# Gating, recurrence and state in pairs of tiles, with the changes of merge, weight loads and tail beside it

## The chip, the cores and the metric

The kernel runs on the 8 cores of one Trainium2 chip. Core c takes half of one of the four sequences: 2048 rows (the half c mod 2), with the 2048 rows ahead of it as a halo. All cores run the same program and exchange nothing. The time is that of the slowest core, in microseconds (us) on the device; the median of three runs is given.

Engines: TensorE (PE) multiplies matrices, VectorE (DVE) and ScalarE (ACT) work on tiles, GpSimd (POOL) does a few of them and issues weight DMAs, SyncE (SP) issues the other DMAs. Each runs its own list in order and waits on semaphores (`s_...` counted by engines, `d_...` by DMAs).

## What is computed

```
proj = x @ w_in + b_in            # q, k, v, g_attn, u_lru, g_lru, merge gates
attn = dilated band attention in three head groups, combined, * silu(g_attn)
u = conv4(u_lru)
r = sigmoid(u @ Wr + br);  i = sigmoid(u @ Wi + bi)      # block diagonal
a = exp(-8 * r * softplus(-lam));  m = sqrt(1 - a * a)
h_t = a_t * h_(t-1) + m_t * i_t * u_t                     # scan over positions
y_a = attn @ w_attn_proj;  y_b = (h * silu(g_lru)) @ w_lru_proj
out = (sig(gA) * y_a + sig(gB) * y_b) @ w_out + b_out
y = layer_norm(2**0.25 * x + out)
```

## The kernel before

Everything lies with channels on the 128 partitions and positions along the free dimension; a tile is 128 channels by 512 positions. The program has three stages: attention (with its projections), recurrence, merge with output.

**Recurrence.** 8 channel tiles (`ch`) by two halves (`hf`: 0 the halo, 1 the core's own rows) are 16 units of four tiles. One loop over `step` runs on PE, ACT and DVE alike, 76 steps; tile `t` is at another place of the pipeline in each step. In step s:
- PE: gates of tile s-3 (L652 into `pX` or `pY`, L655 into `pS`), in every second step a z tile (the projection of the output gate, eight matmuls of the helper L511), the convolution of tile s-1 (L672, four matmuls), the projection of tile s (L511, eight matmuls). The last three share four PSUM banks in turn.
- ACT: tanh of both gates of tile s-3 (L813, L817), the two exps (L821, L822) to `As` and `Ms`; in step 4v+6 the square root over the unit's 2048 positions (L827), which needs another function table; in z steps a copy and a tanh (L834, L835).
- DVE: the z product of the step before (L974); the product with the output gate (L984, half 1 only); for tile s-7 the multiply by the input gate (L995) and the scan (L1012), which from a unit's first tile on wait for its square root; the gate product of tile s-3 (L1022, to `ICs`); the convolution's bias of tile s-1 (L1031, to `Ct`); the evacuation of projection s (L1056 in half 0, L1059 in half 1). The state is in `Ht`, two buffers of 512.

The order within a step is written out; DVE's is zz, tail, main, gate product, bias, evacuation. `Ct` has three buffers, `thr` one, `thi` two.

**End of attention.** Each of four quarters of a pair of heads goes through gather (SP), reciprocal (L907, DVE), write and spread (SP), and two products (L914, L917, DVE), at points set by `ends`; the last ones lie in the first steps of the recurrence.

**Merge.** 32 tiles (four column blocks of eight): gates A and B (L511), y_a (L723, 4 matmuls), y_b (L733, 8 matmuls); ACT two tanh (L844, L846); DVE two products and a sum. From the second block on PE does the output of one 128-row group in every second tile (L696), and DVE residual (L1066), moments (L1074, L1079), and the normalising in two operations (L1090, L1094); POOL raises to -1/2 (L1210). Rows 11 to 15 are left when the tiles are done. The weights go over the recurrence's buffers: `WAP` over `As[0]`, `WLP` over `Ms[0]` and `ICs[0]`, `WO` over `As[1]` and `Ms[1]`. POOL issues them (L1197, L1199 after the 60th scan, L1202 after the 64th).

## Time and profile before

| what | value |
|---|---|
| median of 3 runs | 1228.2 us (1227.17 to 1233.23) |
| the profiled execution's own time | 1230.89 us |
| its span, slowest core (core 1) | 1229.3 us |
| spans of the eight cores | 1211.6 to 1229.3 us |
| mean granted clock of core 1 | 0.941 |
| busy: PE, DVE, ACT, POOL | 1014.8, 844.2, 553.7, 389.4 us |

The span is that of one core between its first and last instruction; the execution's own time has some 1.6 us around it. Busy is the time in which an engine executes something, summed over stages with different limits, so the share of the whole span says little about any one of them. A granted clock of 1.00 is 2.4 GHz for TensorE, 0.50 is 1.2 GHz.

### The profile page before, as it was taken

The numbers are of one execution on the slowest core, as the hardware profiler recorded it, in microseconds if no ns is written. First come the engines' busy times: TensorE is split into PE (matmuls) and PEld (weight loads), VectorE is DVE, ScalarE is ACT, GpSimd is POOL, SyncE is SP. The second block draws the span as 40 slices with busy tenths as digits, with TensorE's granted clock in tenths as the row PEclk, the third lists the DMA queues.
The fourth block names the chain that finished last, engine by engine and source line by source line (L and its number), as shares of the span: only waits on it lengthen the run. The fifth ranks groups of instructions, "written<-read, shape, count | busy, mean of one in ns | idle before, by whom it ended". The sixth has DMA issues, their size and how long they took to land.

```text
span 1229.3 us, 23797 instructions; the slowest of 8 cores (1211.6 to 1229.3 us)
## 1 busy us (share of the span) xinstructions
PE 1014.8 (83%) x7520; PEld 533.6 (43%) x7520; DVE 844.2 (69%) x1126; ACT 553.7 (45%) x716; POOL 389.4 (32%) x435
## 2 busy tenths in 40 slices
PE   3598899797989899887777787887872999999981
PEld 1255565375547545555233333333330444444430
DVE  1347567767776776865479998989894336666676
ACT  2224433442443453442288989888982211111100
POOL 3238646764666765865000000000023000000011
PEclk9889989998999999996899999999996999999996
DMA  9993213321231214222101011100089400111121
GB/s 152 191 181 84 56 36 72 81 44 39 65 90 38 66 38 94 62 54 36 35 9 18 1 18 18 18 3 15 2 138 181 110 1 35 69 70 69 69 103 69
DMA packets 57961, 77.71 MB, mean 63 GB/s; under 512 B 12400, under 2 KB 37232, under 8 KB 57840
## 3 DMA queue, kind: packets, MB, share of 16 engines
q0 software_dynamic: 22000, 33.10, 17.6%
q1 hardware_dynamic: 35840, 43.09, 11.1%
q8 instruction: 64, 1.05, 0.3%
q14 instruction: 57, 0.47, 0.1%
HBM read 85.40 MB, written 8.45 MB: 76 GB/s over the span
## 4 chain that ended last, share of the span: by engine, by line
PE 49%; issue 13%; DVE 12%; DMA 11%; ACT 5%; POOL 4%; SPq 3%; DVEq 1%; another core or an unknown queue 0%; POOLq 0%; ACTq 0%
PE pA L511 15%; PE pA L608 5%; DMA s_XT<-xT 4%; PE pB L511 4%; PE pT L511 3%; DMA s_arena<-s_arena 3%; DVE s_arena L891 3%; PE pY L733 2%; PE pSS L733 2%; PE pT L608 2%; PE pB L608 2%; DMA s_arena<-wlp 2%; ACT L813 2%; PE pT L696 2%; PE pB L696 2%
## 5 line engine op out<-in xcount | busy, mean ns | idle before, releaser
L511 PE MATMUL pA<-s_XT,s_wbf 128*128 128x512 bf16 x928 | 226.7, 391 | 39.0 <-DMA s_XT<-xT 28.7
L891 DVE TENSOR_TENSOR s_arena<-s_arena 128x512 bf16<-128x512 f32 x120 | 160.9, 1344 | 60.1 <-POOL s_arena L1153 51.5
L1153 POOL TENSOR_TENSOR s_arena<-s_arena 128x512 f32<-128x512 bf16 x120 | 160.3, 1345 | 111.1 <-DMA s_arena<-s_arena 109.5
L511 PEld LDWEIGHTS pA<-s_XT,s_wbf 128*128 128x128 bf16 x928 | 89.4, 100 | 151.8 <-issue 55.9
L1161 POOL TENSOR_SCALAR_AFFINE_SELECT s_arena<-s_arena 128x512 bf16<-128x512 bf16 x96 | 88.7, 924 | 118.9 <-ACT s_arena L770 118.5
L511 PE MATMUL pB<-s_XT,s_wbf 128*128 128x512 bf16 (+1 forms) x472 | 113.9, 387 | 14.4 <-DMA s_XT<-xT 7.9
L511 PE MATMUL pA<-s_XT 128*128 128x512 bf16 x512 | 118.2, 385 | 8.5 <-ACT s_arena L835 8.5
L770 ACT ACTIVATE s_arena<-pSS 128x1024 bf16<-128x1024 f32 x96 | 99.6, 1038 | 47.8 <-PE pSS L558 47.5
L511 PE MATMUL pT<-s_XT,s_wbf 128*128 128x512 bf16 x456 | 109.4, 383 | 0.2 <-DMA s_XT<-xT 0.2
L1132 POOL DMA_DIRECT2D s_wbf<-win x56 | 31.6, 566 | 240.8 <-PE pB L511 240.0
L844 ACT ACTIVATE s_wbf<-pA,s_cst 128x512 f32<-128x512 f32 x32 | 22.0, 688 | 175.7 <-PE pA L511 175.7
L1210 POOL TENSOR_TENSOR s_CB<-s_CB,s_cst 128x1 f32<-128x1 f32 x16 | 14.0, 873 | 266.9 <-DVE s_CB L1083 266.9
L1012 DVE TENSOR_TENSOR_SCAN s_arena<-s_arena 128x512 f32<-128x512 f32 x64 | 81.7, 1276 | 7.3 <-DVE s_arena L1004 1.4
L608 PE MATMUL pA<-s_wbf,s_XT 128*128 128x128 bf16 x1152 | 82.7, 237 | 0.0
L511 PEld LDWEIGHTS pA<-s_XT 128*128 128x128 bf16 x512 | 50.7, 99 | 71.3 <-issue 12.7
L608 PEld LDWEIGHTS pA<-s_wbf,s_XT 128*128 128x128 bf16 x1152 | 78.8, 133 | 3.6 <-issue 2.5
L1163 POOL TENSOR_SCALAR_AFFINE_SELECT s_arena<-s_arena 128x512 bf16<-128x512 bf16 x96 | 77.0, 802 | 0.0
L511 PEld LDWEIGHTS pB<-s_XT,s_wbf 128*128 128x128 bf16 x472 | 45.4, 102 | 72.2 <-issue 30.5
L791 ACT ACTIVATE s_arena<-pA,s_cst 128x512 bf16<-128x512 f32 x60 | 41.2, 687 | 70.0 <-PE pA L511 53.3
L511 PEld LDWEIGHTS pT<-s_XT,s_wbf 128*128 128x128 bf16 x456 | 43.1, 99 | 53.6 <-issue 6.0
L791 ACT ACTIVATE s_arena<-pB,s_cst 128x512 bf16<-128x512 f32 (+1 forms) x32 | 20.7, 647 | 89.4 <-PE pB L511 79.1
L672 PE MATMUL pA<-s_arena 128*128 128x512 bf16 x128 | 33.7, 386 | 29.5 <-DVE s_arena L1059 18.0
(144 smaller groups left out, 1806.2 us busy)
## 6 DMA issues: line engine op xcount, KB each, us to landing
s_arena<-s_arena SPq DMA_DIRECT2D x232, 64.0 KB, 2.1
s_wbf<-win POOLq DMA_DIRECT2D x56, 256.0 KB, 4.2
s_XT<-xT POOLq DMA_DIRECT2D x8, 1024.0 KB, 49.2
s_arena<-xres SPq DMA_DIRECT2D x16, 512.0 KB, 3.2
y<-s_arena SPq DMA_DIRECT2D x16, 512.0 KB, 2.6
s_arena<-tab SPq DMA_DIRECT2D x16, 256.0 KB, 7.8
s_arena<-rd SPq DMA_DIRECT2D x32, 128.0 KB, 3.4
s_XT<-win POOLq DMA_DIRECT2D x16, 256.0 KB, 14.4
```

The source lines that it names most:

```text
L511: ins = pe.matmul(dst, lhsT=w[:, 128 * kc:128 * kc + 128], rhs=mov(kc), start=(kc == 0), stop=(kc == 7))
L608: ins = pe.matmul(bank[:, 128 * q:128 * q + 128], lhsT=x_keys(kc, d, tile), rhs=wbf[k % NW][:, 128 * kc:128 * kc + 128], start=(kc == 0), ...
L672: ins = pe.matmul(bank[:, 0:512], lhsT=DG[:, 128 * tap:128 * tap + 128], rhs=Us[hf][:, UO + 512 * j - 3 + tap:UO + 512 * j - 3 + tap + 512 ...
L696: ins = pe.matmul(banks[hf], lhsT=MGv[(tt // 4) % 2][:, kc, 128 * (tt % 4):128 * (tt % 4) + 128], rhs=WO[kc // 4][:, 1024 * (kc % 4) + 512 ...
L733: ins = pe.matmul(YB[t % 2][:, 0:512], lhsT=WLP[kc // 4][:, 1024 * (kc % 4) + 128 * dc:1024 * (kc % 4) + 128 * dc + 128], rhs=HGv[:, kc, s ...
L770: act.activation(out=PP[step % NP], in_=pSS[:, 0:1024], func=AF.Exp, scale=0.125).then_inc(s_ex, 1)
L791: act.activation(out=kn[rope % NKN][:, 0:cols], in_=src, func=AF.Identity, bias=bias, scale=1.0).then_inc(s_ev, 1)
L891: dve.tensor_tensor(out=dst, in0=a, in1=b, op=ALU.add).then_inc(s_rope, 1)
L1012: dve.tensor_tensor_scan(out=hb[:], data0=As[hf][:, sl], data1=Ms[hf][:, sl], initial=first, op0=ALU.mult, op1=ALU.add).then_inc(s_h, 1)
L1153: pool.tensor_tensor(out=t2[i % NT2][:, 0:cols], in0=ks[i % NKS][:, 0:cols], in1=tabs[1 if half == "m" else 3][:, c0:c0 + cols], op=ALU.mu ...
L1161: pool.affine_select(out=p[:, :, 0, :], in_=p[:, :, 0, :], pattern=[[0, 4], [-1, 128]], base=0, channel_multiplier=1, compare_op=ALU.is_ge ...
L1163: pool.affine_select(out=p[:, :, 1, :], in_=p[:, :, 1, :], pattern=[[0, 4], [1, 128]], base=0, channel_multiplier=-1, compare_op=ALU.is_ge ...
```

## The change

In the recurrence:
- The banks `pX` and `pY` become one tile `pXY`, so that ACT and DVE can work on two tiles in one instruction of 1024 columns: both tanh, both exps, the gate product, the multiply, the scan and the product with the output gate, in every second step. Projection, convolution, its bias, the gate matmuls and the z work stay at 512. `Ct` has four buffers (two pairs), `thr` and `thi` one of 1024 each.
- The scan writes its state over `ICs`, the gated input, and `Ht` goes.

Beside it: the finish of attention's quarters comes one point later (`p == 5`); PE's gates of merge tile t+1 stand ahead of y_a and y_b of tile t, and the first may start after 30 of 32 z tiles; the merge weights are loaded in pieces, each as soon as its piece of the recurrence's buffers is free; for rows 11 to 14 of the output the last operation (scale and add of the layer norm) goes from DVE to ACT (scale) and POOL (add).

```diff
-            if 1 <= p <= 4:
+            if 1 <= p <= 5 and p != 4:
...
-        pX = ps("pX", [128, 512], F32)
-        pY = ps("pY", [128, 512], F32)
+        pXY = ps("pXY", [128, 1024], F32)
+        pX, pY = pXY[:, 0:512], pXY[:, 512:1024]
...
-        Ct = [cv.bf16(512) for _ in range(3)]
-        thr = cv.f32(512)
-        thi = [cv.f32(512) for _ in range(2)]
+        Ct2 = [cv.bf16(1024) for _ in range(2)]
+        Ct = [Ct2[i // 2][:, 512 * (i % 2):512 * (i % 2) + 512] for i in range(4)]
+        thr = cv.f32(1024)
+        thi = cv.f32(1024)
...
-        Ht = [cv.f32(512) for _ in range(2)]
...
+        SHARED = range(11, 15)
...
+        HGJ = [15, 15, 16, 16]
...
-                        pe.wait_ge(s_th, t - 1)
-                    pe.matmul(RB[t % 2][:, 0:512], lhsT=BDR[:, 128 * ch:128 * ch + 128], rhs=Ct[t % 3][:], start=True, stop=True).then_inc(s_gt, 1)
+                        pe.wait_ge(s_th, t // 2)
+                    pe.matmul(RB[t % 2][:, 0:512], lhsT=BDR[:, 128 * ch:128 * ch + 128], rhs=Ct[t % 4][:], start=True, stop=True).then_inc(s_gt, 1)
...
-            pe.wait_ge(s_zt, 32)
+            pe.wait_ge(s_zt, 30)
...
+            def merge_gates(t):
+                j, dc = t // 8, t % 8
+                if j == 0:
+                    pe.wait_ge(d_wg[dc], 32)
+                if t:
+                    pe.wait_ge(s_thA, t)
+                mm8(pA[0][:, 0:512], WG(2 * dc), lambda kc: xcols(kc, 2048 + 512 * j, 512)).then_inc(s_gA, 1)
+                if t:
+                    pe.wait_ge(s_thB, t)
+                mm8(pA[1][:, 0:512], WG(2 * dc + 1), lambda kc: xcols(kc, 2048 + 512 * j, 512)).then_inc(s_gB, 1)
+
+            merge_gates(0)
+            for t in range(32):
+                j, dc = t // 8, t % 8
                 sl = slice(512 * j, 512 * j + 512)
...
-                        pe.wait_ge(s_hg, 28 + j + 1)
...
+                if t < 31:
+                    merge_gates(t + 1)
...
+                if dc == 0:
+                    pe.wait_ge(s_hg, HGJ[j])
...
-                if 0 <= t < 4 * NU:
-                    (ch, hf), j = UNITS[t // 4], t % 4
-                    sl = slice(512 * j, 512 * j + 512)
+                if 0 <= t < 4 * NU and t % 2:
+                    (ch, hf), j, p = UNITS[t // 4], t % 4, t // 2
+                    sl = slice(512 * j - 512, 512 * j + 512)
                     act.wait_ge(s_gt, 2 * t + 1)
-                    if t:
-                        act.wait_ge(s_M, t)
-                    act.activation(out=thr[:], in_=RB[t % 2][:, 0:512], func=AF.Tanh, bias=col2(D_HBR + ch), scale=0.5).then_inc(s_th, 1)
+                    if p:
+                        act.wait_ge(s_M, p)
+                    act.activation(out=thr, in_=pXY[:, 0:1024], func=AF.Tanh, bias=col2(D_HBR + ch), scale=0.5).then_inc(s_th, 1)
                     act.wait_ge(s_gt, 2 * t + 2)
-                    if t >= 2:
-                        act.wait_ge(s_ic, t - 1)
-                    act.activation(out=thi[t % 2][:], in_=IB[t % 2][:, 0:512], func=AF.Tanh, bias=col2(D_HBI + ch), scale=0.5).then_inc(s_ti, 1)
-                    act.wait_ge(s_th, t + 1)
-                    if t >= 8:
-                        act.wait_ge(s_h, t - 7)
-                    act.activation(out=As[hf][:, sl], in_=thr[:], func=AF.Exp, bias=col2(D_HSC + ch), scale=col2(D_HSC + ch)).then_inc(s_A, 1)
-                    act.activation(out=Ms[hf][:, sl], in_=thr[:], func=AF.Exp, bias=col2(D_SC1 + ch), scale=col2(D_SC1 + ch)).then_inc(s_M, 1)
+                    if p:
+                        act.wait_ge(s_ic, p)
+                    act.activation(out=thi, in_=pSS[:, 0:1024], func=AF.Tanh, bias=col2(D_HBI + ch), scale=0.5).then_inc(s_ti, 1)
+                    act.wait_ge(s_th, p + 1)
+                    if p >= 4:
+                        act.wait_ge(s_h, p - 3)
+                    act.activation(out=As[hf][:, sl], in_=thr, func=AF.Exp, bias=col2(D_HSC + ch), scale=col2(D_HSC + ch)).then_inc(s_A, 1)
+                    act.activation(out=Ms[hf][:, sl], in_=thr, func=AF.Exp, bias=col2(D_SC1 + ch), scale=col2(D_SC1 + ch)).then_inc(s_M, 1)
                 for v in range(NU):
                     ch, hf = UNITS[v]
                     if step == 4 * v + 6:
-                        act.wait_ge(s_M, 4 * v + 4)
+                        act.wait_ge(s_M, 2 * v + 2)
...
+            for tt in SHARED:
+                x, m = row[tt % 4], mv[tt % 2]
+                act.wait_ge(s_yg, tt + 1)
+                act.wait_ge(s_rs, tt + 1)
+                act.activation(out=x, in_=x, func=AF.Identity, scale=m[:, 3:4]).then_inc(s_sc, 1)
...
-                    if p == 4:
+                    if p == 5:
...
-                if step < 4:
+                if step < 5:
...
-                        dve.scalar_tensor_tensor(out=HGv[:, ch, sl], in0=HGv[:, ch, sl], scalar=0.5, in1=Ht[(4 * v + j) % 2][:],
+                    if j in (0, 2) and hf == 1:
+                        sl = slice(512 * j, 512 * j + 1024)
+                        dve.wait_ge(s_zz, 2 * tails + 2)
+                        dve.wait_ge(s_h, 2 * v + j // 2 + 1)
+                        dve.scalar_tensor_tensor(out=HGv[:, ch, sl], in0=HGv[:, ch, sl], scalar=0.5, in1=ICs[1][:, sl],
                                                  op0=ALU.mult, op1=ALU.mult).then_inc(s_hg, 1)
                         tails += 1
...
-                    if not 0 <= j < 4:
+                    if j not in (0, 2):
                         continue
-                    sl = slice(512 * j, 512 * j + 512)
+                    sl = slice(512 * j, 512 * j + 1024)
                     dve.wait_ge(s_sq, v + 1)
-                    dve.wait_ge(s_ic, 4 * v + j + 1)
+                    dve.wait_ge(s_ic, mains + 1)
                     dve.scalar_tensor_tensor(out=Ms[hf][:, sl], in0=Ms[hf][:, sl], scalar=0.5, in1=ICs[hf][:, sl], op0=ALU.mult,
                                              op1=ALU.mult).then_inc(s_mm, 1)
-                    hb, pb = Ht[mains % 2], Ht[(mains + 1) % 2]
...
                     first = 0.0
                     if hf == 1 and j == 0:
-                        dve.tensor_scalar(out=hinit[:, 0:1], in0=pb[:, 511:512], scalar1=col(C_FLAG), scalar2=None,
+                        dve.tensor_scalar(out=hinit[:, 0:1], in0=ICs[0][:, 2047:2048], scalar1=col(C_FLAG), scalar2=None,
...
                     elif j:
-                        first = pb[:, 511:512]
+                        first = ICs[hf][:, 512 * j - 1:512 * j]
                     dve.wait_ge(s_mm, mains + 1)
-                    dve.tensor_tensor_scan(out=hb[:], data0=As[hf][:, sl], data1=Ms[hf][:, sl], initial=first, op0=ALU.mult,
+                    dve.tensor_tensor_scan(out=ICs[hf][:, sl], data0=As[hf][:, sl], data1=Ms[hf][:, sl], initial=first, op0=ALU.mult,
...
-                    hf, j = UNITS[t // 4][1], t % 4
-                    sl = slice(512 * j, 512 * j + 512)
-                    dve.wait_ge(s_ti, t + 1)
-                    if t >= 8:
-                        dve.wait_ge(s_mm, t - 7)
-                    dve.scalar_tensor_tensor(out=ICs[hf][:, sl], in0=thi[t % 2][:], scalar=1.0, in1=Ct[t % 3][:], op0=ALU.add,
+                if 0 <= t < 4 * NU and t % 2:
+                    hf, j, p = UNITS[t // 4][1], t % 4, t // 2
+                    sl = slice(512 * j - 512, 512 * j + 512)
+                    dve.wait_ge(s_ti, p + 1)
+                    if p >= 4:
+                        dve.wait_ge(s_h, p - 3)
+                    done = sum(UNITS[i // 2][1] for i in range(p - 3))
+                    if done:
+                        dve.wait_ge(s_hg, done)
+                    dve.scalar_tensor_tensor(out=ICs[hf][:, sl], in0=thi, scalar=1.0, in1=Ct2[p % 2], op0=ALU.add,
                                              op1=ALU.mult).then_inc(s_ic, 1)
...
+                if tt in SHARED:
+                    return
+                if tt == 15:
+                    dve.wait_ge(s_yo, 15)
...
-            pool.wait_ge(s_h, 60)
-            for kc in range(4):
-                pool.dma_start(out=WAP[:, 1024 * kc:1024 * kc + 1024], in_=wap_d[kc]).then_inc(d_wap, 16)
-            for kc in range(8):
-                pool.dma_start(out=WLP[kc // 4][:, 1024 * (kc % 4):1024 * (kc % 4) + 1024], in_=wlp_d[kc]).then_inc(d_wlp, 16)
-            pool.wait_ge(s_h, 64)
-            for kc in range(8):
-                pool.dma_start(out=WO[kc // 4][:, 1024 * (kc % 4):1024 * (kc % 4) + 1024], in_=wo_d[kc]).then_inc(d_wo, 16)
-
-
+            for q in range(4):
+                at_q = slice(1024 * q, 1024 * q + 1024)
+                if q % 2 == 0:
+                    pool.wait_ge(s_h, 29 + q // 2)
+                pool.dma_start(out=WAP[:, at_q], in_=wap_d[q]).then_inc(d_wap, 16)
+                pool.dma_start(out=WLP[0][:, at_q], in_=wlp_d[q]).then_inc(d_wlp, 16)
+            pool.wait_ge(s_h, 31)
+            for q in range(4):
+                pool.dma_start(out=WLP[1][:, 1024 * q:1024 * q + 1024], in_=wlp_d[4 + q]).then_inc(d_wlp, 16)
+            for q in range(4):
+                at_q = slice(1024 * q, 1024 * q + 1024)
+                if q % 2 == 0:
+                    pool.wait_ge(s_h, 31 + q // 2)
+                pool.dma_start(out=WO[0][:, at_q], in_=wo_d[q]).then_inc(d_wo, 16)
+                pool.dma_start(out=WO[1][:, at_q], in_=wo_d[4 + q]).then_inc(d_wo, 16)
+
+
+            pool.wait_ge(d_bc[2], 16)
             for tt in range(16):
                 m = mv[tt % 2]
                 pool.wait_ge(s_ve, tt + 1)
                 if tt >= 2:
                     pool.wait_ge(s_yo, tt - 1)
                 pool.tensor_tensor(out=m[:, 3:4], in0=m[:, 2:3], in1=col(C_MHALF), op=ALU.pow).then_inc(s_rs, 1)
+                if tt in SHARED:
+                    x = row[tt % 4]
+                    pool.wait_ge(s_sc, tt - 10)
+                    pool.tensor_tensor(out=x, in0=x, in1=bcb[2], op=ALU.add).then_inc(s_yo, 1)
```

How the instructions lie on the engines, first ACT around a square root in the middle of the recurrence. L813 and L817 are the tanh of the gates, L821 and L822 the exps, L827 the root, L834 and L835 the z tile. Before:

```order
L813 ACTIVATE s_arena<-pY,s_cst 128x512 [waits s_gt,s_M]
L817 ACTIVATE s_arena<-pSS,s_cst 128x512 [waits s_gt,s_ic]
L821 ACTIVATE s_arena<-s_arena,s_cst 128x512 [waits s_th]
L822 ACTIVATE s_arena<-s_arena,s_cst 128x512
L827 ACTIVATE s_arena<-s_arena,s_cst 128x2048 [waits s_M]
L813 ACTIVATE s_arena<-pX,s_cst 128x512 [waits s_gt,s_M]
L817 ACTIVATE s_arena<-pSS,s_cst 128x512 [waits s_gt,s_ic]
L821 ACTIVATE s_arena<-s_arena,s_cst 128x512 [waits s_th]
L822 ACTIVATE s_arena<-s_arena,s_cst 128x512
L834 ACTIVATE s_arena<-pA,s_cst 128x512 [waits s_zp]
L835 ACTIVATE s_arena<-pA,s_cst 128x512
```

And after the change, where they have the lines 821, 825, 829, 830, 835, 842 and 843:

```order
L821 ACTIVATE s_arena<-pXY,s_cst 128x1024 [waits s_gt,s_M]
L825 ACTIVATE s_arena<-pSS,s_cst 128x1024 [waits s_gt,s_ic]
L829 ACTIVATE s_arena<-s_arena,s_cst 128x1024 [waits s_th]
L830 ACTIVATE s_arena<-s_arena,s_cst 128x1024
L835 ACTIVATE s_arena<-s_arena,s_cst 128x2048 [waits s_M]
L842 ACTIVATE s_arena<-pA,s_cst 128x512 [waits s_zp]
L843 ACTIVATE s_arena<-pA,s_cst 128x512
```

Four activations of 1024 stand between the last gate matmul and the root, where four of 512 stood; behind the root comes a z tile instead of the next tile's gates.

DVE in the steps that begin with a unit's first multiply. Before (one step, L995 multiply, L1012 scan, L1022 gate product, L1031 bias, L1059 evacuation, L974 z product, and the next multiply):

```order
L995 SCALAR_TENSOR_TENSOR s_arena<-s_arena 128x512 [waits s_sq,s_ic]
L1012 SCALAR_TENSOR_TENSOR s_arena<-s_arena 128x512 [waits s_h,s_hg,s_mm]
L1022 SCALAR_TENSOR_TENSOR s_arena<-s_arena 128x512 [waits s_ti,s_mm]
L1031 TENSOR_SCALAR s_arena<-pT,s_cst 128x512 [waits s_cv,s_gt,s_ic]
L1059 TENSOR_SCALAR s_arena<-pB,s_cst 128x512 [waits s_lp,s_cv,s_ub]
L974 SCALAR_TENSOR_TENSOR s_arena<-s_arena 128x512 [waits s_zt]
L995 SCALAR_TENSOR_TENSOR s_arena<-s_arena 128x512 [waits s_sq,s_ic]
```

After, two steps (L1008 multiply, L1022 scan, L1044 bias, L1069 evacuation, L987 z product, L1035 gate product):

```order
L1008 SCALAR_TENSOR_TENSOR s_arena<-s_arena 128x1024 [waits s_sq,s_ic]
L1022 SCALAR_TENSOR_TENSOR s_arena<-s_arena 128x1024 [waits s_h,s_mm]
L1044 TENSOR_SCALAR s_arena<-pB,s_cst 128x512 [waits s_cv,s_gt,s_ic]
L1069 TENSOR_SCALAR s_arena<-pA,s_cst 128x512 [waits s_lp,s_cv,s_ub]
L987 SCALAR_TENSOR_TENSOR s_arena<-s_arena 128x512 [waits s_zt]
L1035 SCALAR_TENSOR_TENSOR s_arena<-s_arena 128x1024 [waits s_ti,s_h,s_hg]
L1044 TENSOR_SCALAR s_arena<-pA,s_cst 128x512 [waits s_cv,s_gt,s_ic]
L1069 TENSOR_SCALAR s_arena<-pT,s_cst 128x512 [waits s_lp,s_cv,s_ub]
```

Multiply and scan of both tiles are now in one step, ahead of that step's bias and evacuation, and the gate product is in the next.

PE at the start of the merge, after the change (L514 gates, L732 y_a, L742 y_b); before, the second pair of L514 groups stood behind y_b:

```order
L514 MATMUL pA<-s_XT 128x512 [waits s_zt,s_c,s_u,s_th,s_ti,d_wg0]
L514 MATMUL pA<-s_XT 128x512 x15
L514 MATMUL pA<-s_XT 128x512 [waits d_wg1,s_thA]
L514 MATMUL pA<-s_XT 128x512 x7
L514 MATMUL pA<-s_XT 128x512 [waits s_thB]
L514 MATMUL pA<-s_XT 128x512 x7
L732 MATMUL pXY<-s_AG,s_arena 128x512 [waits d_wap]
L732 MATMUL pXY<-s_AG,s_arena 128x512 x3
L742 MATMUL pXY<-s_arena 128x512 [waits d_wlp,s_hg]
```

The gates of tile 1 moved ahead of the two groups that wait for loaded weights.

## Rows read from the trace of the kernel before

**Rows 1.** Busy time by stretch; columns: PE, PEld, DVE, ACT, POOL, granted clock, DMA share, GB/s.

```profile
620.66:923.91 303.25, 241.21 (x1053) 100.97 (x1051) 272.09 (x402) 261.46 (x347) 16.82 (x32) 0.98 0.15 24
923.91:950.99 27.08, 6.22 (x20) 2.32 (x21) 12.31 (x16) 5.08 (x8) 7.98 (x16) 0.65 1.06 189
```

**Rows 2.** The square roots: line L827 as a group, and the fifteenth in the timeline.

```profile
L827 ACT ACTIVATE s_arena<-s_arena,s_cst x16: 2001/2002/2002, 618.7 to 921.9; 128x2048 f32<-128x2048 f32 x16
...
904.38 2.00 ACT L827 ACTIVATE s_arena<-s_arena,s_cst 128x2048 f32<-128x2048 f32 x1
```

**Rows 3.** Timeline of DVE in two steps; columns: start, us, engine, line, operation.

```profile
845.27 0.69 DVE L995 SCALAR_TENSOR_TENSOR s_arena<-s_arena 128x512 f32<-128x512 f32 x1 [0.97 <-ACT s_arena L827]
...
848.46 0.74 DVE L1031 TENSOR_SCALAR s_arena<-pA,s_cst 128x512 bf16<-128x512 f32 x1
849.12 0.80 DVE L1056 TENSOR_SCALAR s_arena<-pA,s_cst 128x512 bf16<-128x512 f32 x1
...
851.55 0.69 DVE L995 SCALAR_TENSOR_TENSOR s_arena<-s_arena 128x512 f32<-128x512 f32 x1
852.34 1.28 DVE L1012 TENSOR_TENSOR_SCAN s_arena<-s_arena 128x512 f32<-128x512 f32 x1
853.54 0.67 DVE L1022 SCALAR_TENSOR_TENSOR s_arena<-s_arena 128x512 f32<-128x512 f32 x1
```

**Rows 4.** Timeline of PE behind a wait for DVE, and the gates ahead of rows 5.

```profile
850.28 1.02 PE L672 MATMUL pT<-s_arena 128*128 128x512 bf16 x4 [2.24 <-DVE s_arena L1056]
...
852.87 0.38 PE L652 MATMUL pX<-s_arena 128*128 128x512 bf16 x1
...
853.30 1.89 PE L511 MATMUL pA<-s_XT,s_wbf 128*128 128x512 bf16 x8
...
858.75 0.38 PE L652 MATMUL pY<-s_arena 128*128 128x512 bf16 x1
```

**Rows 5.** Timeline of ACT from gates to table load, and a root.

```profile
843.10 2.00 ACT L827 ACTIVATE s_arena<-s_arena,s_cst 128x2048 f32<-128x2048 f32 x1
...
859.28 0.69 ACT L813 ACTIVATE s_arena<-pY,s_cst 128x512 f32<-128x512 f32 x1 [2.06 <-PE pY L652]
859.87 0.68 ACT L817 ACTIVATE s_arena<-pSS,s_cst 128x512 f32<-128x512 f32 x1
860.44 0.81 ACT L821 ACTIVATE s_arena<-s_arena,s_cst 128x512 f32<-128x512 f32 x1
861.14 0.81 ACT L822 ACTIVATE s_arena<-s_arena,s_cst 128x512 f32<-128x512 f32 x1
862.02 1.28 ACT L827 ACT_TABLE_LOAD   x1
```

**Rows 6.** The residual of the output stage, the shape 1024 on DVE.

```profile
L1066 DVE SCALAR_TENSOR_TENSOR s_arena<-s_arena 128x1024 f32<-128x1024 f32 x16 | 19.5, 1218 | 0.0
```

**Rows 7.** The exp of attention, the shape 1024 on ACT.

```profile
L770 ACT ACTIVATE s_arena<-pSS 128x1024 bf16<-128x1024 f32 x96 | 99.6, 1038 | 47.8 <-PE pSS L558 47.5
```

**Rows 8.** A wait of PE with low clock behind it, and the clock there.

```profile
727.31 1.87 PE L672 MATMUL pT<-s_arena 128*128 128x512 bf16 x4 [2.27 <-DVE s_arena L1056]
...
731.45 0.38 PE L652 MATMUL pX<-s_arena 128*128 128x512 bf16 x1
...
728.00:730.00 2.00, 2.00 (x6) 0.73 (x5) 1.90 (x4) 1.79 (x3) 0.00 (x0) 0.50 0.00 0
```

**Rows 9.** Timeline of DVE, first steps of the recurrence.

```profile
594.68 0.69 DVE L914 TENSOR_TENSOR s_arena<-s_arena 128x512 f32<-128x512 f32 x1 [3.79 <-DMA s_arena<-rd]
```

**Rows 10.** The hole: PE, POOL's issues, and the time to landing of the first.

```profile
950.99 3.57 PE L733 MATMUL pY<-s_arena 128*128 128x512 bf16 x8 [16.45 <-DMA s_arena<-wlp]
...
921.33 2.12 POOL L1197 DMA_DIRECT2D s_arena<-wap  x4 [24.24 <-DVE s_arena L1012]
...
s_arena<-wap POOLq DMA_DIRECT2D x4, 256.0 KB, 7.4
```

**Rows 11.** Timeline of DVE in the tail.

```profile
1198.78 1.28 DVE L1094 SCALAR_TENSOR_TENSOR s_arena<-s_arena,s_CB 128x1024 f32<-128x1024 f32 x1 [0.66 <-POOL s_CB L1210]
```

84 lines of the change are left out of this document (33 added, 51 removed).

## Prediction

> **What bounds the kernel now.** I read the busy time by stretch first. In the recurrence, from 620.66 to 923.91 us, VectorE (DVE) is busy for 272.1 of 303.3 us, ScalarE (ACT) for 261.5 and TensorE (PE) for 241.2: nobody is idle much and nobody is full. Behind it lie 27.1 us in which PE works for 6.2 [rows 1]. So the questions are which chain sets the pace of the recurrence, and what the hole waits for.
>
> The recurrence is 16 units of four tiles. Its clock is the square root, once per unit: the first starts at 618.7 us, the fifteenth at 904.38, the last at 921.9 [rows 2]. That is 285.7 us for 14 units, **20.4 us each**, and 17.5 for the last, which has no more projections behind it.
>
> One loop runs through every engine, and I price it by start-to-start times. Square root ends; DVE starts the multiply (L995) 0.17 later, the scan follows it after 0.79, the next instruction after 1.20; the gate product (L1022) takes 0.6, the bias of the convolution (L1031) 0.66 [rows 3]. The evacuation of the projection (L1056) starts then, and PE's convolution 1.16 after it [rows 3, 4]. PE: convolution and projection 2.59, gates 0.43, z projection 1.73 (eight matmuls at the 0.216 us of those twelve), and, one step on, 2.59 again; ACT's first tanh starts 0.53 after PE's gate matmul [rows 4, 5]. ACT: tanh 0.59, tanh 0.57, exp 0.70, exp 0.88, table load 1.28, square root 2.00 [rows 5]. Together: 4.58 for DVE and the hand-over to PE, 7.34 for PE, 0.53, 6.02 = **18.5, and 1.9 below the real 20.4**. So today that loop has slack, and a second one (ACT's four tiles after the root, then DVE's in-order queue) binds.
>
> **The recurrence after the change.** The order of the instructions shows that every step of that loop stays, once per unit, and that all wide ones lie on it.
> - DVE: the multiply is 1024 wide. 512 more columns cost 0.53 (1.218 us for 1024 against 0.69 for 512 [rows 3, 6]), so 1.32 to the scan. The scan of 1024 columns does not occur. Bounds: 1.20+0.53 if it streamed like the multiply, 2.40 if nothing is shared. I take 2.33, as 1.28 for 512 against 0.69 for the multiply says two passes a column. The gate product leaves this step (-0.6). New: 0.17+1.32+2.33+0.66+1.16 = 5.64.
> - ACT: both tanh and both exp are 1024 wide. The root, 2048 wide, takes 2.00 against 0.69 for 512 [rows 5]: 0.86 ns a column, 0.44 for 512 more. The exp of attention, 1.04 for 1024 [rows 7], would say 0.35; but the rows next to it, on the same functions and operands as the changed ones, are those of the recurrence, so I take 0.44 and keep 0.35 as the lower end (22.5 us a unit below, 5 us less in all). Four times 0.44 on 6.02 = 7.78. Before, only the last tile stood between PE's gates and the root; now the last pair does. The waits that are new with the shared buffers (PE's gates for the tanh of the pair before, tanh for the gate product of the pair before, the gate product for the scan four pairs back) are all met half a unit earlier.
> - The Trainium skill, "ScalarE: Activation LUTs", section on what ACT_TABLE_LOAD costs, gives 280 ns plus 0.833 ns a column with a pointer bias and 186 plus the same without. By that the attention's exp, without a pointer bias, is the cheaper form (its row, 1.04 us, agrees), a pair's tanh would take 1.13 us, and the unit would be 0.05 shorter than by my slope.
> - PE: while DVE waits for the root PE stands before the convolution. Today one such wait of 2.24 us falls on every second unit [rows 4]. Now DVE's answer comes at 5.64 after the root, and PE runs dry before: its gates for the pair start 8.3 before the root's end (0.53+7.78), then follow 8.2 of its own work (gates twice 0.43, twice convolution and projection, z) and some 1.2 of waiting. It ends 1.2 after the root and stands 4.3 us, in every unit.
> - The granted clock. After a wait of 2.27 us at 727.31 the clock was 0.50 (1.2 GHz) where it was 1.00 before; four matmuls took 1.87 us for 1.02, and full clock was back 4.14 us on [rows 8]. After other waits of 2.24 it stayed up [rows 4]. Over the hole behind the recurrence the mean is 0.65 [rows 1]. I take low clock in each unit: convolution and projection 4.14 instead of 2.59.
>
> Sum: 5.64 + 4.14 + 0.43 + 1.73 + 2.59 + 0.53 + 7.78 = **22.8 us a unit**, against 20.4. Nothing covers it: DVE's own work per unit, 18.1 us (272.1 over 15 units), gets shorter by some 0.9 by merging, so the second loop no longer binds. 14 units: **+33.7**. The last one: convolution 5.64 after the root, it, the gates and z in some 5 us at low clock, z's two activations (1.2, now ahead of the pair on ACT), 7.8 to the root: 19.7 against 17.5, **+2.2**.
>
> **The other parts.**
> - Finish of attention one half-step later: DVE waits 3.79 us for the spread inverse [rows 9] ahead of an inversion, a bias and an evacuation that PE needs. The DMA chain (gather, invert, write, spread) keeps its length; I count 2.5 back and 1.7 lost for the wider ACT in the first unit: **-0.8**, bounds -4 and +2.
> - Merge: PE's first L733 starts at 950.99, 27.1 after the end of the last root (923.91), after 16.45 us of waiting for its weights; these DMAs are issued from 921.33 [rows 10]. Now eight of twelve go out one unit earlier and are down before that root. The last four wait for the first half of the last scan: 0.17+1.32+2.33, 4 us after the root; four issues and the 7.4 us to landing of the first weights [rows 10] make 13. PE's other work (ACT's last z and tile 0's tanh until 4.5, tile 1's gates at low clock 5.2, L723 1.0) is done by 10.7. 27.1 less 13.0 = 14.1; the 3.5 of tile 1's gates are by then done; and the low clock after the wait, 3.57 for eight matmuls at 950.99, touches less: 1.4. **-19.0**. Bounds: -7 if the last four share the engines with W_out's four behind them, -22 if PE's own chain is all.
> - The order inside the merge costs nothing: PE is full there, with the same matmuls; ACT has the 2.59 and more of other tiles between a tanh and the bank's next use.
> - Tail: the last five rows are DVE's chain. For four of them L1094 goes to ACT and POOL, with 1.28 less 0.08 of overlap and the 0.66 waited for POOL [rows 11]: 1.86 to 1.94 each. ACT and POOL work beside the next row's 5.7 us. **-7.7**, bound -3 if POOL's reads slow DVE's.
>
> **Sum:** -0.8 + 33.7 + 2.2 - 19.0 - 7.7 = **+8.4 us**. The profiled execution took 1230.9, so 1239.3; the median of the runs is 2.7 below it, so **1236.6**.
>
> **Rivals.**
> 1. **The clock stays up** (ends faster). Some waits of 2.24 did not bring it down [rows 4], and nothing shows 4.3 in this stage. Then 1.55 less per unit, 15 times: -23, so 1213. It decides as soon as low clock follows in fewer than four units of ten. Against it: the longer of the two waits, 2.27, is already low, and behind 16.45 the matmuls are slow [rows 8, 10]. If it falls in about half of the units: 1225.
> 2. **Merging pays** (faster). If the engines' queues bound, and the loop not, each unit would lose the shared fixed times: twice 0.26 on the multiply, twice 0.07 on the scan and on the gate product, once on the product with the output gate, 0.9 of 20.4 in all. -13.5, with start, merge and tail -41: 1187. Against it: the loop's sum, whose parts are all rows. The Trainium skill, "Perfetto Trace Analysis", section on optimizing Scalar/DVE operations, says that grouping helps a saturated engine, and that where they are not saturated but cause bubbles on others, breaking up can be better. DVE's 272 of 303 us and PE's waits make it the second sentence that fits here; by the first it is this rival.
> 3. **The last four weights are late** (slower): the merge gains 7, not 19: 1249.
>
> That the change does not do what it says is excluded by the order: it has half the wide instructions.
>
> **How the numbers follow.** 0.5%, 6 us, is about what a measurement tells from no change. Forecast 0.50 (its own spread, ±4 on the loop and ±3 on the rest, puts 0.42 into slower, 0.08 into same); low clock in half of the units 0.18, same; rival 1 0.14, faster but for 0.01; rival 2 0.05, faster; rival 3 0.13, slower. Slower 0.55, same 0.27, faster 0.18. The range, 1212 to 1249, takes in rivals 1 and 3 and leaves out rival 2 and ends beyond.
>
> **What would show it.** Right: roots 22.5 to 23.1 us apart; one PE wait of about 4.3 before the convolution in every unit with matmuls of 0.43 behind it; DVE waiting 3 to 4 us for the root per unit; ACT tanh at 1.13. Merge's first weights-bound matmul 13 us after the last root; final rows 5.7 apart. Wrong: roots 21.3 apart at full clock (rival 1), 19.5 (rival 2), DVE without a wait at the root, or a merge wait for weights past 18 us.

## The result, and the profile after the change

Three runs of the changed kernel took **1267.35 us** in the median (1265.73 to 1269.17), against 1228.2 before: ratio 1.0308, 95% interval 1.0259 to 1.0357, or 39 us slower. I had said 1236.6, range 1212 to 1249. The sign was right, the size was not.

The profiled execution took 1267.35 us and its slowest core, core 5, 1265.8. Busy time of that core by stretch (the columns are PE, PEld, DVE, ACT, POOL, granted clock, DMA share, GB/s): the recurrence between its first and last square root, the hole behind it, then 6 us behind one of PE's waits, and the 12 us after these.

```profile
626.10:976.60 350.50, 271.06 (x1061) 110.74 (x1059) 260.03 (x298) 233.82 (x225) 18.45 (x35) 0.86 0.16 25
978.60:994.40 15.80, 6.04 (x20) 2.24 (x20) 11.40 (x10) 6.21 (x9) 6.34 (x12) 0.74 0.67 100
820.30:826.40 6.10, 6.10 (x16) 2.22 (x17) 3.36 (x9) 1.35 (x2) 0.00 (x0) 0.55 0.23 42
826.50:838.60 12.10, 11.10 (x52) 4.86 (x51) 8.16 (x9) 8.92 (x9) 0.00 (x0) 1.00 0.01 2
```

Before, the recurrence took 303.25 us at clock 0.98 and DVE was busy for 272.1 of them [rows 1]. Now it takes some 350 at 0.86, and both DVE and ACT have less work than before, in more time.

The square roots as a group, and who waited for them:

```profile
L835 ACT ACTIVATE s_arena<-s_arena,s_cst x16: 2001/2002/2003, 624.1 to 976.6; 128x2048 f32<-128x2048 f32 x16
...
  DVE s_arena L1008: 47.0, 16
```

976.6 less 624.1, over 15, is **23.5 us a unit**, where it was 20.2 on the same count [rows 2]. One unit in the middle, from one root to the next (timeline: start, duration, engine, line):

```profile
812.82 2.00 ACT L835 ACTIVATE s_arena<-s_arena,s_cst 128x2048 f32<-128x2048 f32 x1
...
814.99 1.23 DVE L1008 SCALAR_TENSOR_TENSOR s_arena<-s_arena 128x1024 f32<-128x1024 f32 x1 [2.78 <-ACT s_arena L835]
...
816.32 2.29 DVE L1022 TENSOR_TENSOR_SCAN s_arena<-s_arena 128x1024 f32<-128x1024 f32 x1
...
818.53 0.73 DVE L1044 TENSOR_SCALAR s_arena<-pT,s_cst 128x512 bf16<-128x512 f32 x1
819.17 0.74 DVE L1072 TENSOR_SCALAR s_arena<-pB,s_cst 128x512 bf16<-128x512 f32 x1
...
820.27 1.87 PE L675 MATMUL pA<-s_arena 128*128 128x512 bf16 x4 [4.13 <-DVE s_arena L1072]
...
821.93 3.62 PE L514 MATMUL pA<-s_XT,s_wbf 128*128 128x512 bf16 x8
...
825.35 0.61 PE L655 MATMUL pXY<-s_arena 128*128 128x512 bf16 x1
...
826.01 1.89 PE L514 MATMUL pT<-s_XT,s_wbf 128*128 128x512 bf16 x8
...
827.74 1.03 PE L675 MATMUL pB<-s_arena 128*128 128x512 bf16 x4
...
830.33 0.38 PE L655 MATMUL pXY<-s_arena 128*128 128x512 bf16 x1
...
830.86 1.11 ACT L821 ACTIVATE s_arena<-pXY,s_cst 128x1024 f32<-128x1024 f32 x1 [1.54 <-PE pXY L655]
...
834.00 1.23 ACT L830 ACTIVATE s_arena<-s_arena,s_cst 128x1024 f32<-128x1024 f32 x1
...
835.31 1.28 ACT L835 ACT_TABLE_LOAD   x1
836.61 2.00 ACT L835 ACTIVATE s_arena<-s_arena,s_cst 128x2048 f32<-128x2048 f32 x1
```

It is the loop of the prediction, in its order. Root's end to convolution 5.45 (I had 5.64), **convolution and projection 5.08** (I had 4.14), gates and z 2.39, the next convolution and projection 2.59, to the first tanh 0.53, ACT from there to the root's end 7.75: 23.79 from start to start. The wait of PE before the convolution is 4.13 here, and 4.13 to 4.52 over the units of this core.

The end of the recurrence and the start of the merge:

```profile
976.58 2.00 ACT L835 ACTIVATE s_arena<-s_arena,s_cst 128x2048 f32<-128x2048 f32 x1
...
983.03 5.18 PE L514 MATMUL pA<-s_XT 128*128 128x512 bf16 x16 [6.17 <-ACT s_wbf L852]
...
983.18 2.12 POOL L1220 DMA_DIRECT2D s_arena<-wlp  x4 [10.45 <-DVE s_arena L1022]
...
985.25 0.57 POOL L1225 DMA_DIRECT2D s_arena<-wo  x1
...
988.05 1.03 PE L732 MATMUL pXY<-s_AG,s_arena 128*128 128x512 bf16 x4
...
994.43 3.57 PE L742 MATMUL pXY<-s_arena 128*128 128x512 bf16 x8 [5.36 <-DMA s_arena<-wlp]
```

The hole is 15.85 us, where it was 27.1 [rows 10]. The last rows, and PE's last wait in the merge:

```profile
1230.29 3.57 PE L700 MATMUL pB<-s_arena 128*128 128x512 bf16 x8 [5.46 <-DVE s_arena L1087]
...
1244.82 1.28 DVE L1103 SCALAR_TENSOR_TENSOR s_arena<-s_arena,s_CB 128x1024 f32<-128x1024 f32 x1
...
1246.61 1.15 ACT L859 ACTIVATE s_arena<-s_arena,s_CB 128x1024 f32<-128x1024 f32 x1 [4.52 <-POOL s_CB L1235]
...
1247.90 2.35 POOL L1239 TENSOR_TENSOR s_arena<-s_arena 128x1024 f32<-128x1024 f32 x1 [1.39 <-ACT s_arena L859]
...
1250.50 1.28 DVE L1103 SCALAR_TENSOR_TENSOR s_arena<-s_arena,s_CB 128x1024 f32<-128x1024 f32 x1
```

Rows are 5.68 apart, and ACT and POOL work beside them.

**The sum, from the two profiled executions** (core 1 before, core 5 after). Each stretch goes from one landmark to the next (the last root's own 2.0 us is the same in both and left out), and together they are the whole difference of 36.5 us between the two executions. The last output group is taken at the start of its last matmul.

| stretch | before | after | change | predicted |
|---|---|---|---|---|
| start to first root | 618.7 | 624.1 | +5.4 | -0.8 |
| first to last root (15 units) | 303.2 | 352.5 | +49.3 | +35.9 |
| last root's end to first y_b | 27.1 | 15.85 | -11.2 | -14.1 |
| first y_b to last output group | 251.8 | 252.0 | +0.2 | -4.9 |
| last output group to last normalise | 18.9 | 11.7 | -7.2 | -7.7 |

### The profile page after: what moved, and what is told of

It reads as the page before. It is cut to its first block, busy times and chain, and to the rows that moved or that the text cites. A ratio compares the mean times of both kernels' runs of the same rounds, so it can differ in the third digit from the quotient of the medians.

```text
span 1265.8 us, 23126 instructions; the slowest of 8 cores (1249.6 to 1265.8 us)
## 1 busy us (share of the span) xinstructions
PE 1042.9 (82%) x7520; PEld 544.5 (43%) x7520; DVE 829.8 (66%) x1010; ACT 529.8 (42%) x592; POOL 391.4 (31%) x439
## 3 DMA queue, kind: packets, MB, share of 16 engines
q1 hardware_dynamic: 35840, 43.09, 11.2%
## 4 chain that ended last, share of the span: by engine, by line
PE 54%; issue 13%; DVE 13%; DMA 11%; SPq 3%; POOL 3%; ACT 2%; DVEq 1%; POOLq 0%; ACTq 0%
PE pA L514 17%; PE pB L514 6%; PE pA L611 5%; DMA s_XT<-xT 3%; DMA s_arena<-s_arena 3%; DVE s_arena L904 3%; PE pT L514 3%; PE pA L675 3%; PE pXY L742 2%; PE pXY L584 2%; PE pT L611 2%; PE pSS L742 2%; PE pB L700 2%; PE pT L700 2%; PE pT L675 2%
## 5 line engine op out<-in xcount | busy, mean ns | idle before, releaser
L514 PE MATMUL pA<-s_XT,s_wbf 128*128 128x512 bf16 x928 | 235.9, 403 | 30.3 <-DMA s_XT<-xT 28.3
L904 DVE TENSOR_TENSOR s_arena<-s_arena 128x512 bf16<-128x512 f32 x120 | 156.5, 1308 | 62.2 <-POOL s_arena L1170 55.6
L1170 POOL TENSOR_TENSOR s_arena<-s_arena 128x512 f32<-128x512 bf16 x120 | 155.9, 1308 | 116.3 <-DMA s_arena<-s_arena 106.9
L514 PEld LDWEIGHTS pA<-s_XT,s_wbf 128*128 128x128 bf16 x928 | 91.7, 103 | 151.1 <-issue 61.8
L514 PE MATMUL pB<-s_XT,s_wbf 128*128 128x512 bf16 (+1 forms) x472 | 122.1, 407 | 15.2 <-DVE s_arena L886 9.3
L1178 POOL TENSOR_SCALAR_AFFINE_SELECT s_arena<-s_arena 128x512 bf16<-128x512 bf16 x96 | 88.6, 923 | 125.0 <-ACT s_arena L778 124.7
L514 PE MATMUL pA<-s_XT 128*128 128x512 bf16 x512 | 118.3, 385 | 6.2 <-ACT s_wbf L852 6.2
L514 PE MATMUL pT<-s_XT,s_wbf 128*128 128x512 bf16 x456 | 109.3, 383 | 8.0 <-DVE s_arena L886 6.1
L514 PEld LDWEIGHTS pB<-s_XT,s_wbf 128*128 128x128 bf16 x472 | 47.2, 106 | 77.6 <-issue 38.9
L514 PEld LDWEIGHTS pA<-s_XT 128*128 128x128 bf16 x512 | 50.7, 99 | 69.1 <-issue 10.9
L675 PE MATMUL pA<-s_arena 128*128 128x512 bf16 x128 | 40.4, 447 | 47.8 <-DVE s_arena L1072 34.7
L1022 DVE TENSOR_TENSOR_SCAN s_arena<-s_arena 128x1024 f32<-128x1024 f32 x32 | 74.8, 2336 | 3.9 <-DVE s_arena L1014 1.4
L1180 POOL TENSOR_SCALAR_AFFINE_SELECT s_arena<-s_arena 128x512 bf16<-128x512 bf16 x96 | 74.0, 770 | 0.0
L514 PEld LDWEIGHTS pT<-s_XT,s_wbf 128*128 128x128 bf16 x456 | 43.3, 99 | 62.6 <-issue 15.6
L1008 DVE SCALAR_TENSOR_TENSOR s_arena<-s_arena 128x1024 f32<-128x1024 f32 x32 | 39.1, 1221 | 47.0 <-ACT s_arena L835 47.0
```

The lines of the kernel that those rows point to most:

```text
L514: ins = pe.matmul(dst, lhsT=w[:, 128 * kc:128 * kc + 128], rhs=mov(kc), start=(kc == 0), stop=(kc == 7))
L675: ins = pe.matmul(bank[:, 0:512], lhsT=DG[:, 128 * tap:128 * tap + 128], rhs=Us[hf][:, UO + 512 * j - 3 + tap:UO + 512 * j - 3 + tap + 512 ...
L904: dve.tensor_tensor(out=dst, in0=a, in1=b, op=ALU.add).then_inc(s_rope, 1)
L1022: dve.tensor_tensor_scan(out=ICs[hf][:, sl], data0=As[hf][:, sl], data1=Ms[hf][:, sl], initial=first, op0=ALU.mult, op1=ALU.add).then_inc( ...
L1170: pool.tensor_tensor(out=t2[i % NT2][:, 0:cols], in0=ks[i % NKS][:, 0:cols], in1=tabs[1 if half == "m" else 3][:, c0:c0 + cols], op=ALU.mu ...
L1178: pool.affine_select(out=p[:, :, 0, :], in_=p[:, :, 0, :], pattern=[[0, 4], [-1, 128]], base=0, channel_multiplier=1, compare_op=ALU.is_ge ...
```

## The experiments

Theory A: the loop through the root, with the low clock behind PE's wait, sets the pace. Theory B: queues and widths on DVE do, whatever PE does. Theory C: only the clock costs, and at full clock the loop does not bind. All ratios are to the kernel before, run beside it on the same chip. A period is last root less first root over 15, from the traces of all eight cores. The change itself: 1.0308, period 23.5.

| run | what | ratio (95% interval) | period, us |
|---|---|---|---|
| e1_warm | change, PE kept busy | 0.9966 (0.9941 to 0.9991) | 21.0 |
| e2_as_late | change, one exp behind the root | 0.9929 (0.9897 to 0.9962) | 20.6 to 20.8 |
| e3_act_512 | change, ACT at 512 | 0.9858 (0.9808 to 0.9907) | 20.2 to 20.4 |
| e4_dve_512 | change, DVE's main at 512 | 0.9932 (0.9902 to 0.9962) | 20.7 |
| e5_rest | before, with all the rest | 0.9866 (0.9846 to 0.9887) | 20.2 to 20.3 |
| e6_rest_p4 | e5, finish at its old point | 0.9865 (0.9837 to 0.9892) | 20.2 to 20.4 |
| e7_best_p4 | e1, e2, e3 together, old finish | 0.9773 (0.9746 to 0.9800) | 19.4 |
| e8_gates_back | change, merge gates in old order | 1.0292 (1.0271 to 1.0313) | 23.5 to 23.6 |
| e9_best2_p4 | e7, last merge weights earlier, W_out later | 0.9811 (0.9765 to 0.9856) | 19.4 |
| e10_best2_p5 | e9, finish later | 0.9777 (0.9752 to 0.9802) | 19.4 |
| e11_before_warm | before, PE kept busy | 0.9993 (0.9979 to 1.0007) | 20.1 |
| e12_finish_alone | before, finish later | 1.0041 (1.0012 to 1.0070) | 20.2 to 20.3 |

**e1: the clock alone.** Twelve matmuls on constant data fill most of PE's wait.

```diff
                     bank = bank4(("c", t))
+                    if t % 4 == 3:
+                        for _ in range(12):
+                            pe.matmul(bank[:, 0:512], lhsT=BDR[:, 0:128], rhs=BDR[:, 0:512], start=True, stop=True)
                     pe.wait_ge(s_u, t + 1)
```

> The changed kernel, with 12 more matmuls of 512 columns on constant data ahead of PE's wait for the evacuation, once a unit (they write the bank that the convolution then overwrites). Theory A (the loop through the square root, with low clock behind PE's wait, sets the period): the wait shrinks from 4.1-4.5 us to 1.6-1.9, the clock stays at 1.00 in the recurrence, convolution and projection behind it take 2.59 instead of 5.08, and the roots stand 21.3 us apart (23.8 less 2.5); the time falls by 35 to 38 us, to about 1231. Theory B (queues and widths of DVE set the period whatever PE does): period 23.8 as it is, time 1267. Theory C (only the clock costs, the loop does not bind at full clock): the period falls below 20.6, the time below 1222.

The stage by the windows view, and the matmuls at one root (e1, core 1):

```profile
625.00:940.00 315.00, 274.34 (x1251) 119.98 (x1249) 259.66 (x298) 236.03 (x226) 18.47 (x35) 1.00 0.18 27
```

```profile
841.26 2.75 PE L673 MATMUL pA<-s_arena 128*128 128x512 bf16 x12
...
845.22 1.02 PE L678 MATMUL pA<-s_arena 128*128 128x512 bf16 x4 [1.21 <-DVE s_arena L1075]
...
846.08 1.89 PE L514 MATMUL pA<-s_XT,s_wbf 128*128 128x512 bf16 x8
```

The time fell by 42 us against the change, where 35 to 38 were expected. The clock is 1.00 over the whole stage, and convolution and projection take 2.6 us again. 23.5 became 21.0, and the loop of the prediction with the measured 5.45 and 2.59 sums to 21.1. B is out, since DVE's instructions are the same and the period fell, and the period stayed above the 20.6 that C allows at most. More work on PE made the kernel 3% faster; the bound is a loop whose speed hangs on the clock.

**e2: one exp off the loop.** The exp to `As` of a unit's second pair goes behind the root, where ACT changes its table anyway.

```diff
-                    act.activation(out=As[hf][:, sl], in_=thr, func=AF.Exp, bias=col2(D_HSC + ch), scale=col2(D_HSC + ch)).then_inc(s_A, 1)
+                    if p % 2 == 0:
+                        act.activation(out=As[hf][:, sl], in_=thr, func=AF.Exp, bias=col2(D_HSC + ch), scale=col2(D_HSC + ch)).then_inc(s_A, 1)
...
                         act.activation(out=Ms[hf][:], in_=Ms[hf][:], func=AF.Sqrt, bias=col(C_ONE), scale=-1.0).then_inc(s_sq, 1)
+                        act.activation(out=As[hf][:, 1024:2048], in_=thr, func=AF.Exp, bias=col2(D_HSC + ch), scale=col2(D_HSC + ch)).then_inc(s_A, 1)
```

> The changed kernel, with the exp to As of each unit's second pair moved behind the square root. It computes the same. Theory A: 1.1 to 1.24 us leave the loop between PE's gates and the root, PE's wait gets 1.1 shorter (4.2 to about 3.1, still low clock behind it), the roots stand 22.6 apart, the time falls by 17 us to about 1250; if the shorter wait leaves the clock up in some units, more, down to 1240. Theory B (DVE's queue): no change, 1267, or slower by the second scan's wait. Theory C (only the clock): nothing unless the clock stays up.

It gained some 46 us against the change, where 17 to 27 were expected, because the shorter wait left the clock up in two units of three. Two consecutive units of its core 6:

```profile
831.35 2.00 ACT L837 ACTIVATE s_arena<-s_arena,s_cst 128x2048 f32<-128x2048 f32 x1
...
838.87 1.02 PE L675 MATMUL pA<-s_arena 128*128 128x512 bf16 x4 [2.70 <-DVE s_arena L1076]
...
851.42 2.00 ACT L837 ACTIVATE s_arena<-s_arena,s_cst 128x2048 f32<-128x2048 f32 x1
...
859.25 1.87 PE L675 MATMUL pT<-s_arena 128*128 128x512 bf16 x4 [3.15 <-DVE s_arena L1073]
860.91 3.62 PE L514 MATMUL pB<-s_XT,s_wbf 128*128 128x512 bf16 x8
...
874.66 2.00 ACT L837 ACTIVATE s_arena<-s_arena,s_cst 128x2048 f32<-128x2048 f32 x1
```

With the clock up the unit takes 20.07, and theory A says 21.1 - 1.1 = 20.0. With it down behind the same place it takes 23.24. On cores 3 and 6 the convolution was slow in 5 of 15 units each (and in part of one more on core 6).

**e3 and e4: which width costs.** e3 takes ACT back to 512 columns (the tanh of each tile to its half of `thr` and `thi`, both exps likewise), e4 takes back DVE's multiply, scan and the product with the output gate.

```diff
# e3
-                if 0 <= t < 4 * NU and t % 2:
+                if 0 <= t < 4 * NU:
...
+                    sl, h = slice(512 * j, 512 * j + 512), slice(512 * (t % 2), 512 * (t % 2) + 512)
...
-                    act.activation(out=thr, in_=pXY[:, 0:1024], func=AF.Tanh, bias=col2(D_HBR + ch), scale=0.5).then_inc(s_th, 1)
+                    act.activation(out=thr[:, h], in_=pXY[:, h], func=AF.Tanh, bias=col2(D_HBR + ch), scale=0.5).then_inc(s_th, 1)
# e4
-                    if j not in (0, 2):
+                    if not 0 <= j < 4:
                         continue
-                    sl = slice(512 * j, 512 * j + 1024)
+                    sl = slice(512 * j, 512 * j + 512)
```

> The changed kernel with ScalarE's tanh and exp back at 512 columns (twice as many), DVE as changed. Theory A: of the loop's growth ACT's part goes, 4 x 0.42 to 0.44 = 1.7 us; the period becomes 22.1 if the low clock stays (wait of 2.6 to 2.9 us, mixed by what the trace of before shows), down to 20.4 if it does not; time 1217 to 1243. Theory B: 1267 unchanged, or slower, since ACT has more work (about 1.3 us a unit).

> The changed kernel with DVE's multiply, scan and the product with the output gate back at 512 columns, ACT and the gate product as changed. Theory A: between root and bias 0.17+0.79+1.20 instead of 0.17+1.32+2.33, so 1.66 leave the loop; period 22.1 at low clock (PE waits 2.5 to 2.8), down to 20.4 if the clock stays up; time 1217 to 1243. Theory B (merging on DVE is what costs, by its queue): the same fall, but then e3 should give none. If A holds, e3 and e4 give about the same.

e3 undoes the whole loss of the recurrence (its ratio is that of e5 below), e4 most of it. e3's period lies below the 20.4 to 22.1 that were expected. Its gain, 4.4% against the change, refutes B as well: ACT does more work in it, 255.25 us of 300 or 17.2 a unit, for 15.7 in the change, DVE's wide instructions stay, and the kernel is faster. What the Trainium skill says in "Perfetto Trace Analysis", section on optimizing Scalar/DVE operations (break up what isn't saturated but makes others wait), is borne out by it. Three convolutions of e3 behind the root, on core 7:

```profile
692.69 1.02 PE L675 MATMUL pT<-s_arena 128*128 128x512 bf16 x4 [2.78 <-DVE s_arena L1069]
...
712.05 1.86 PE L675 MATMUL pA<-s_arena 128*128 128x512 bf16 x4 [2.23 <-DVE s_arena L1072]
...
733.41 1.03 PE L675 MATMUL pT<-s_arena 128*128 128x512 bf16 x4 [2.63 <-DVE s_arena L1069]
```

19.36 from the first to the second, 21.36 with the low clock between: theory A says 21.1 - 1.76 = 19.3. The wait of 2.23 is followed by slow matmuls and those of 2.78 and 2.63 are not. e4 was to equal e3 and did not (20.7 against 20.2), with the clock up in most units. Its trace (core 7) shows a second wait: scan and the wide gate product (1.20) now meet in one step ahead of bias and evacuation, and PE waits for them on the way to the next root:

```profile
808.86 1.02 PE L675 MATMUL pB<-s_arena 128*128 128x512 bf16 x4 [1.08 <-DVE s_arena L1069]
```

The loop of 19.45 (21.1 less the 1.66 us that DVE saves between root and bias) and this 1.08 make 20.5; the other 0.2 is not accounted for.

**e5, e6, e12: everything but the pairs, and the finish.** e5 is the kernel before with the other four edits; e6 leaves the finish where it was; e12 moves only the finish.

```diff
# e5, the loads, by scans of 512
+            for q in range(4):
+                at_q = slice(1024 * q, 1024 * q + 1024)
+                pool.wait_ge(s_h, 57 + q)
+                pool.dma_start(out=WAP[:, at_q], in_=wap_d[q]).then_inc(d_wap, 16)
+                pool.dma_start(out=WLP[0][:, at_q], in_=wlp_d[q]).then_inc(d_wlp, 16)
...
# e6, against e5
-            if 1 <= p <= 5 and p != 4:
+            if 1 <= p <= 4:
# e12, against before
-            if 1 <= p <= 4:
+            if 1 <= p <= 5 and p != 4:
```

> The kernel before with everything of the change but the paired recurrence: finish of attention one point later, merge gates ahead, weights in pieces (each after its own scan of 512), last rows shared with ACT and POOL. My theory (the recurrence alone made the loss, +49 us; attention lost 6.6 us by the later finish; merge and tail gained): period 20.2-20.3 as before, first weights-bound matmul 14-15 us after the root instead of 22.5, final rows 7.2 less: 8 + 7.2 - 6.6 = 9 us less than before, ratio 0.993. Rival (the attention's 6.6 is scatter between executions or comes from the wide ScalarE work of the first unit): 15 us less, ratio 0.988. Rival (gains of merge and tail exist only because the slow recurrence spread the loads): 0 to 4 us less.

> As e5, with the finish of attention's quarters at its old point (4). Theory (the later finish costs in the attention): the first convolution starts 6 us earlier than in e5 (587 against 593) and the time is 6 us below e5, ratio 0.988. Rival (finish is not the cause): the same as e5 within 2 us.

> The kernel before with the finish of attention's quarters one point later and nothing else. What e5/e6 and e9/e10 leave open: the first root (mean of the cores) was 2.1 and 3.7 us later with the later finish, the time the same. Theory (a small loss, between executions' scatter): first root at 616 to 619 against 614.3, ratio 1.001 to 1.004. Rival (my prediction's term, -0.8, bounds -4 and +2): ratio 0.997 to 1.001. Rival (the whole +6 of the change's start is the finish): ratio 1.005.

e5 is 1.3% faster than before, at the old period. Its hole is 11.7 to 15.0 us over the cores, 13.2 in the mean, against 22.5 before, and the last output group to the last normalise takes 12.1 for 19.1. That is 9.3 and 7.0, together about the ratio's 16.5 us. I had expected 9 us less than before, with 6.6 lost at the start; the ratio came out at the rival's 0.988, though the first root did stand 3.4 us later than before in the mean of the cores. So the paired recurrence alone carries the loss, and the rest is a gain in itself: the rival that it rests on the slower recurrence is out.

e6 shows no loss by the finish in its time, where 6 us were expected, and e12, alone, shows one: 1.5 to 8.6 us. In e12's profiled execution the first root stands at 615.6 in the mean of the cores, 1.4 later than before. The first convolution is no place to read it: in e6 it starts 4.6 us earlier than in e5, but the way from there to the first root is 2.4 longer. In the ratios e9 and e10 lean the other way (with the later finish it is 0.0034 lower, and the intervals overlap). The three pairs give 5, 0 and -4 us for the later finish, so its price in time is not settled. The first root came later with it in all three, by 1.4 (e12), 2.2 (e5 over e6) and 3.7 us (e10 over e9), in the mean of the cores of one execution each.

**e8: the gates' order.** PE's gates of tile t+1 go back behind y_b of tile t.

> The changed kernel with PE's order in the merge as before (gates of tile t ahead of its own y_a and y_b) and the wait for all 32 z tiles. If the look-ahead gained its 3.45 us in the hole and lost them in the tail by lateness of DVE: first y_b at the same place (weights-bound), last output group at the same place, time within 1 us of the change's. If the look-ahead is worth its full 3.45 us: that much slower. If it costs (tile t+1's gates ahead of what DVE waits for): 3 to 5 us faster.

The interval of e8 lies within that of the change. PE's wait ahead of the last row groups, on its slowest core (core 1):

```profile
1232.67 2.66 PE L699 MATMUL pB<-s_arena 128*128 128x512 bf16 x8 [3.48 <-DVE s_arena L1082]
```

With the gates ahead this wait is 5.46, and the first y_b stands as late either way (15.3 after the root's end on this core), since the weights set it. Of the 3.45 us of work that the look-ahead does in the hole, 1.98 came back as more waiting for DVE's chain of a late row group, and some more as low clock behind it (3.57 for eight matmuls, for 2.66 here); these are two executions.

**e11: the same cure on the kernel before.** Six matmuls ahead of the wait of 2.24 us that every second unit has.

> The kernel before, with 6 dummy matmuls ahead of PE's wait of 2.24 us in every second unit. My prediction said that its loop through the root, 18.5 us at full clock, had 1.9 of slack and that another chain (ACT's four tiles, DVE's queue) sets 20.4. Then the clock stays at 1.00, the 1.0 to 2.5 us of slow matmuls go, and the period moves from 20.25 to 20.1-20.2 only: 0 to 2 us off, ratio 0.998 to 1.000. If the loop with its low clock were the bound in before too: 4 to 5 units of 16 less 2.5 us each, 10 to 12 us off, ratio 0.991.

The clock is 0.99 to 1.00 over the stage (before: 0.98 [rows 1]), after one wait of 2.31 at the start of the stage none passes 1.9 us any more (cores 0, 4 and 7), and the period moves from 20.25 to 20.1. So the low clock stood almost wholly off the path before, inside the slack of the loop through the root, and on it after. It is the same cause with two prices: some 0.2 us a unit here, 2.5 there.

**e7, e9, e10: the version that the others point to.** ACT at 512, the last tile's exp to `As` behind the root, six matmuls before the wait. e9 adds, in POOL's list:

```diff
-            pool.wait_ge(s_h, 31)
+            pool.wait_ge(s_hi, 8)
             for q in range(4):
                 pool.dma_start(out=WLP[1][:, 1024 * q:1024 * q + 1024], in_=wlp_d[4 + q]).then_inc(d_wlp, 16)
+            pool.wait_ge(d_wlp, 16 * 8)
```

> The changed kernel with what the first four runs point to: ScalarE at 512 columns, the last tile's exp to As behind the root, 6 dummy matmuls before PE's wait, and the finish of attention at its old point. Theory A: loop of 21.1 at full clock, less 1.76 (ACT at 512) and 0.7 (exp) = 18.6, if DVE's own queue (some 17.5 to 18.1 us of work) allows it; full clock in every unit by the 6 matmuls (wait left 0.6 to 1.3); period 18.6 to 19.2 against 20.2 in e3, so 15 to 24 us below e3's 1218.7, and 6 less by the finish: 1190 to 1198, ratio 0.964 to 0.970. Theory B (another chain, over DVE's queue, stands at 20.2): 1212 to 1218.

> As e7, but the last four merge weights are issued as soon as the last unit's first state is copied (2.5 us ahead of the end of its scan), and W_out's eight only when all merge weights have landed. In e7 the last four were issued at 911.24, with eight of W_out behind them from 913.3, and PE waited 8.80 us for them at 927.20 on its slowest core, 20.6 after the root; the change itself had 11.3 from issue to the first y_b. Theory (they share the DMA engines with W_out: my third rival, at the shorter period): wait under 1.5 us, first y_b 11.5 to 13.5 after the last root's end on every core, 4 to 7 us off the time: 1197 to 1201, ratio 0.971 to 0.974. Rival (the loads already on their way, not W_out, set it): at most 2.5 us off: 1202 to 1205.

> As e9, with the finish of attention's quarters one point later, as in the change. In profiled executions the first root of the five kernels with the later finish started at 617.5 to 621.1 (mean of the cores), of the three with the old point at 612.6 to 615.4, yet e5 and e6 took the same time. Theory (the later finish is a loss of some 5 us that e5 and e6 hid in their scatter): 3 to 6 us above e9. Rival (scatter of the DMA-bound start of a core, no effect of the finish): within 2 us of e9.

e7 is 2.3% faster than the kernel before and 5.2% faster than the change, and yet short of what I expected, 3.0 to 3.6%. The stage of its slowest core:

```profile
620.00:900.00 280.00, 246.63 (x1096) 106.17 (x1117) 253.04 (x295) 251.06 (x334) 16.21 (x31) 1.00 0.16 24
```

The clock is full and DVE busy for 253 of 280 us. DVE's list around a root:

```profile
827.21 1.02 PE L678 MATMUL pA<-s_arena 128*128 128x512 bf16 x4 [1.80 <-DVE s_arena L1076]
...
828.74 2.00 ACT L840 ACTIVATE s_arena<-s_arena,s_cst 128x2048 f32<-128x2048 f32 x1
...
830.21 0.81 DVE L1076 TENSOR_SCALAR s_arena<-pT,s_cst 128x512 bf16<-128x512 f32 x1 [0.96 <-PE pT L514]
...
830.94 1.22 DVE L1014 SCALAR_TENSOR_TENSOR s_arena<-s_arena 128x1024 f32<-128x1024 f32 x1
```

The multiply follows the evacuation without a wait for the root, and the evacuation waited for PE, which had waited for the evacuation before. The list of who waited for the root's line says it for all 16 units of this core (us in all, times):

```profile
DVE s_arena L1014: 3.9, 2
```

In the change it was 47.0 us in 16 of 16. By this trace a chain of DVE's list and PE's projections, without the root in it, holds the period at 19.4, where the loop alone would allow 18.6; no run took anything out of that chain. And with the shorter period the loads stand closer together: the hole grew to 17.7 us in the mean (16.0 to 20.6). e9 issues the last four merge weights some 2.5 us earlier and holds W_out back until they are down; its hole is 2 us shorter (15.8), where 4 to 7 us off the time were expected and nothing measurable came. The last four pieces were down 13.2 to 14.7 us after the first of them was issued, on cores 6 and 0, with nothing of W_out under way and behind four others issued 6 us before them. So W_out was at most a small part; that the merge weights' own total sets the end fits this, but no run reduced it. Of the kernels run, e7 and e10 are the fastest, 0.977 and 0.978 of before; their intervals overlap.

## Why the prediction was wrong, point by point

1. **The loop through the root binds, and its parts.** Right. The clean test is e1: 21.0 against a sum of 21.1 with PE at full clock. My lengths for the wide instructions held: tanh 1.11 for 1.13, scan 2.29 to 2.35 for 2.33, PE's wait 4.13 and 4.52 for 4.3, DVE's wait 2.9 in the mean (47.0 over 16) for 3 to 4. (The 8.2 us of PE's work in my sum need the gates three times, not "twice" as written there; with twice they are 7.8.)
2. **Low clock in each unit.** Right, and this is also **the term that was mis-sized**: "convolution and projection 4.14 instead of 2.59". It measured 5.08. I had taken the time in which the clock came back after a wait of 2.27 us at 727.31 [rows 8], and half the projection was fast again by then. Behind 4.1 to 4.5 us of waiting both groups were slow to the end in the unit shown (1.87 for four, 3.62 for eight), and so was the gate matmul behind them (0.61). 0.94 a unit more makes my 22.8 into 23.7; the units in the middle are 23.6 to 24.0 apart. Over 15 units it is 13.4 us in the table, the largest single part of the 28.1 us between my +8.4 and the +36.5; the start adds 6.2 (point 4), hole and merge together 8.0 (points 5 and 6), the tail 0.5. The bound was within reach: 1.87 for four at low clock [rows 8], three times over, is 5.6 at most, and I did not carry that upper end into the range.
3. **The second loop stands at 20.4 and the first has 1.9 of slack, before.** Right in the main: e11 shows that the loop through the root did not bind. At full clock the first fifteen roots stand 20.26 apart, not 20.4, so some 0.15 of the 20.4 was low clock. Which chain it is that binds there was argued from the order of the instructions, and no run tested it.
4. **The finish: -0.8.** Wrong sign. The first root came 5.4 us later on the two slowest cores, 6.1 in the mean of all. e12 gives the later finish 1.5 to 8.6 us of time, e6 and e10 none; in the first root it was 1.4 to 3.7 us. From first convolution to first root it took 27.0 us in the mean, 0.4 less than before, so the delay stands ahead of that convolution, and I had not priced it. What makes up the rest of the 6.1 stays open.
5. **The hole: -19.** Half right. The first y_b stood 15.85 us behind the root's end on the slowest core (14.5 in the mean), not 13: from the issue of the last four weights to the first y_b 11.3 passed, not 9.5. The saving of 3.5 and 1.4 inside the merge did not come out at its end (e8). And my base was one core: the 27.1 of core 1 [rows 10] was the longest of eight, whose mean was 22.5, so the others could gain only 8.
6. **The order inside the merge costs nothing.** It cost about what it gained: tile 1's gates are done early, and DVE's chain ahead of the last row groups takes it back (e8). That chain was in the trace of before, and I had not asked what follows when PE arrives there earlier:

```profile
1187.49 3.22 PE L696 MATMUL pB<-s_arena 128*128 128x512 bf16 x8 [3.48 <-DVE s_arena L1074]
```

7. **The tail: -7.7.** Right: -7.2, rows 5.68 apart.

Rival 1 (the clock stays up) did not come: the convolution behind the wait was slow in every unit of core 5, in one of them only in part. What it would have given is seen in e1 and e2, whose times are below before's. Rival 2 (merging pays) is refuted by e3 and e5. Rival 3 (the last four weights are late, 7 us gained and not 19) was there in a small part: the hole was 3 us longer than my sum, and the other 5 of the 8 us missing are in the merge behind it (points 5 and 6).

## What to carry to other kernels

Sum the loop through the engine that is waited for before widening anything on it: a wide instruction saves its fixed time on its own engine and adds its whole length to every loop in which its first half was awaited. Where PE waits inside such a loop, price its work behind the wait at low clock to the end of the group, as one case, and at full clock as the other; if they differ by more than the edit is worth, look first for a way to keep PE busy or the wait short. And take a gain in a hole from the mean of the cores, and follow it to the next wait of the same engine before it is booked.

## What the runs showed of the hardware

- **The clock behind a wait is not told by the wait's length in this range.** Convolutions behind the root at low clock (1.87 us for four): 14 of 15 after waits of 4.13 to 4.52, the other in part (the change, core 5); 10 of 30 after 2.68 to 3.53, one more in part (e2, cores 3 and 6), where one of 2.71 was slow and one of 3.41 fast; 5 of 15 after 2.04 to 2.82 (e3, core 7), with two more in part, one of them after 2.04; none in e1 (core 1), where no wait reached 1.9.
- **Work that nobody needs can buy time.** Twelve matmuls (2.75 us of PE) per unit gave back 2.5 us per unit.
- **The scan costs twice the multiply for each further column.** From 512 to 1024 columns it went from 1.28 to 2.35 us in the median, 2.1 ns a column; the multiply from 0.69 to 1.22, 1.0 ns. The Trainium skill, "DVE: opcode table, instruction layouts, handler registers and perf-mode slots", section on datapath and trigger behaviour, puts the built-in scan at half throughput; the trace agrees.
- **POOL's power of one column has two durations.** In the change it took 0.55 us for the first eleven rows and 1.58 to 1.59 for the last five, where DVE's L1103 of 1.28 us starts 0.1 before it. Before the last row DVE waits 0.66 for it. That the two share something was not tried.
